# Token-column variance and reciprocal in the three LayerNorms of a two-layer decoder trunk

**Profile.** How to read it: one execution, slowest core, us unless ns; L and a number is a source line. 1 busy time by engine, 2 the same in 40 slices (tenths; PEclk the granted TensorE clock), 3 DMA queues, 4 the chain that set the end, 5 groups by cost and what they waited for, 6 DMA issues and landing times.

```text
span 1588.0 us, 22730 instructions
## 1 busy us (share of the span) xinstructions
PE 1541.3 (97%) x9009; PEld 1362.4 (86%) x9009; DVE 1120.3 (71%) x1026; ACT 922.0 (58%) x958; POOL 139.9 (9%) x183
## 2 busy tenths in 40 slices
PE   7999999899999899999899999999999999999996
PEld 7989899899999799989678888888888888888785
DVE  5546647644443635567688888888888888888987
ACT  4545444433333654444567776777777777767775
POOL 4103003300002103001400000000000000030000
PEclk9999999999999999999999999999999999999998
DMA  9736444874444345342689999999999999999981
GB/s 307 254 125 225 114 126 149 343 224 147 139 146 153 107 141 160 132 122 91 239 291 366 373 378 326 373 370 376 375 323 381 366 380 369 323 389 376 391 319 60
DMA packets 224825, 410.86 MB, mean 259 GB/s; under 512 B 8400, under 2 KB 110176, under 8 KB 223152
## 3 DMA queue, kind: packets, MB, share of 16 engines
q1 hardware_dynamic: 216848, 380.13, 68.2%
q0 software_dynamic: 7872, 29.26, 5.3%
HBM read 390.84 MB, written 20.48 MB: 259 GB/s over the span
## 4 chain that ended last, share of the span: by engine, by line
PE 90%; DVE 4%; DMA 2%; ACT 2%; issue 1%; POOL 1%; SPq 0%; POOLq 0%; ACTq 0%; DVEq 0%
PE ps L1735 12%; PE ps L1736 12%; PE ps L1737 12%; PE ps L2180 10%; PE ps L2182 10%; PE ps L2181 10%; PE ps L2164 5%; PE ps L2166 5%; PE ps L2165 5%; PE ps L2191 1%; DMA mem_v<-in_cache_mem_v_dram 1%; DMA raw<-in_w_mem_k_dram 1%; PE ps L1932 1%; PE ps L1773 1%; PE ps L1803 1%
## 5 line engine op out<-in xcount | busy, mean ns | idle before, releaser
L1205 DVE TENSOR_TENSOR low<-raw,high 128x2048 fp32r<-128x2048 f32 x264 | 603.5, 2291 | 97.9 <-ACT high L875 96.6
L875 ACT ACTIVATE high<-raw 128x2048 fp32r<-128x2048 f32 x264 | 505.9, 1918 | 207.6 <-PE ps L2182 128.1
L1215 DVE TENSOR_TENSOR low<-raw,high 128x2048 fp32r<-128x2048 f32 (+1 forms) x91 | 206.0, 2267 | 204.5 <-ACT high L868 204.4
L1735 PE MATMUL ps<-xh,high 128*128 128x320 f32 x1088 | 342.6, 315 | 7.8 <-DVE xl L1412 7.3
L1736 PE MATMUL ps<-xh,low 128*128 128x320 f32 x1088 | 337.9, 311 | 0.0
L1737 PE MATMUL ps<-xl,high 128*128 128x320 f32 x1088 | 337.8, 310 | 0.0
L2180 PE MATMUL ps<-high,xeh 128*128 128x512 f32 (+1 forms) x768 | 292.5, 381 | 2.8 <-DVE low L1205 1.9
L2182 PE MATMUL ps<-high,xel 128*128 128x512 f32 (+1 forms) x768 | 289.2, 377 | 0.0
L2181 PE MATMUL ps<-low,xeh 128*128 128x512 f32 (+1 forms) x768 | 288.3, 375 | 0.0
L868 ACT ACTIVATE high<-raw 128x2048 fp32r<-128x2048 f32 (+1 forms) x91 | 172.3, 1893 | 161.4 <-PE ps L1737 140.3
L1735 PEld LDWEIGHTS ps<-xh,high 128*128 128x128 f32 x1088 | 206.0, 189 | 16.9 <-issue 14.1
(11 more groups left out here) (357 smaller groups left out, 1651.8 us busy)
## 6 DMA issues: line engine op xcount, KB each, us to landing
raw<-in_exp_w_gate_dram SPq DMA_DIRECT2D x88, 1024.0 KB, 6.1
raw<-in_exp_w_up_dram SPq DMA_DIRECT2D x88, 1024.0 KB, 6.4
raw<-in_exp_w_down_dram SPq DMA_DIRECT2D x88, 1024.0 KB, 6.2
raw<-in_w_in_dram SPq DMA_DIRECT2D x37, 1024.0 KB, 5.4
ybuf<-zeros POOLq DMA_DIRECT2D x12, 1024.0 KB, 17.7
raw<-in_ffn_w_gate_dram SPq DMA_DIRECT2D x11, 1024.0 KB, 5.3
raw<-in_ffn_w_up_dram SPq DMA_DIRECT2D x11, 1024.0 KB, 5.3
raw<-in_w_o_dram SPq DMA_DIRECT2D x8, 1024.0 KB, 5.1
```

The source lines that it names most:

```text
L875: act.activation(high[(N_DENSE + m) % HI_RING][:, :], raw_moe[s][:, :], ACT.Copy).then_inc(hi_done, 1)
L1205: dve.tensor_tensor(low_moe[s][:, :], raw_moe[s][:, :], high[(N_DENSE + m) % HI_RING][:, :].bitcast(F32), ALU.subtract).then_inc(lo_done, 1)
L1215: dve.tensor_tensor(low[n % RING][:, cols], raw[n % RING][:, cols], high[n % HI_RING][:, cols].bitcast(F32), ALU.subtract).then_inc(lo_don ...
L1735: pe.matmul(out, wh, ah, start=first, stop=False)
```

**Timings so far.**

- median of 3 timed runs: 1588.2 us (1588.1 to 1588.96)
- the profiled execution: 1589.78 us, its span 1588.0 us
- TensorE busy: 1541.3 us, 97% of the span
- VectorE, ScalarE, GpSimd busy: 1120.3, 922.0, 139.9 us
- mean granted TensorE clock: 0.992 of full speed
- LayerNorm 0, 1, 2 in the span: about 274 to 294, 521 to 540, 764 to 779 us

**Reference program.**

```python
def _layer_norm(x, g, b):
    xf = x.astype(jnp.float32)
    mu = jnp.mean(xf, axis=-1, keepdims=True)
    var = jnp.mean(jnp.square(xf - mu), axis=-1, keepdims=True)
    y = (xf - mu) * lax.rsqrt(var + LN_EPS) * g.astype(jnp.float32) + b.astype(jnp.float32)
    return y.astype(x.dtype)
...
        xp = _layer_norm(ALPHA * xp + mix, ln1_g[l], ln1_b[l])
        xp = _layer_norm(ALPHA * xp + _ffn(xp, l, ...), ln2_g[l], ln2_b[l])
```

**Change tried.** It computes mean and mean square a second time in another layout, and the reciprocal from that.

- `token_tile` is new: with a 128-token block of a tile as the stationary operand and two columns of `mean_of` as the moving one, a product gives the mean of each token on that token's partition. Three blocks (`TOKENS`: from token 0, 128 and 192) make a tile. TensorE does this for `S1`, tile 6, tile 7 (bank `TOK_MEAN`) and `S2`, the squares of tile 6 and tile 7 (bank `TOK_SQ`).
- GpSimd's `sums` ends one tile earlier; TensorE takes tile 6 by itself, in the row layout too (three `mean_tile` into `MEAN` in place of two; the two into `VAR` go).
- The mean in rows goes out of PSUM by ScalarE, no more by VectorE. Square of the mean, difference, square root and reciprocal are done on 128x3 values.
- VectorE spreads the reciprocal over diagonal matrices, two whole and one half (`std`, identity times reciprocal times 1024), TensorE multiplies this by `mean_of` into the bank `RSTD_BANK`, and `normal` reads the reciprocal from PSUM.
- Tile 5 is centred before the first round; `KEEP_BUSY` is 2.

```diff
-        stats = [at(f"stats{i}", [P, 7, T], F32, stats_at[i]) for i in range(2)]
+        stats = [at(f"stats{i}", [P, 6, T], F32, stats_at[i]) for i in range(2)]
-        KEEP_BUSY = 7
+        KEEP_BUSY = 2
+        moments = small[:, 32:48].rearrange("p (c t) -> p c t", t=4)
+        TOKEN_MEAN, MEAN_SQ, DEV, RSTD = (moments[:, c, 0:3] for c in range(4))
...
-        MEAN, VAR = 4, 5
+        MEAN, RSTD_BANK, BUSY, TOK_SQ, TOK_MEAN = 4, 5, 3, 6, 7
+        TOKENS = (0, 128, T - 128)
...
             def sums(L):
                 st = stats[L % 2]
-                for f in range(1, KD - 1):
+                for f in range(1, KD - 2):
...
             def layer_norm(L, split, vec):
...
+                act.wait_ge(mean_mm, L + 1)
+                act.activation(stats[L % 2][:, MU, :], ps[:, MEAN, 0:T], ACT.Copy).then_inc(mean_cp, 1)
                 act.wait_ge(var_done, L + 1)
-                act.activation(std[:, :], std[:, :], ACT.Sqrt, bias=eps[:, 0:1]).then_inc(std_done, 1)
+                act.activation(DEV, DEV, ACT.Sqrt, bias=eps[:, 0:1]).then_inc(std_done, 1)
...
             def layer_norm(L, vec):
-                dve.wait_ge(mean_mm, L + 1)
-                st = stats[L % 2]
-                dve.tensor_copy(st[:, MU, :], ps[:, MEAN, 0:T]).then_inc(mean_cp, 1)
+                by_tile = lambda bank: ps[:, bank, 0:6].rearrange("p (t c) -> p t c", c=2)[:, :, 0]
+                dve.wait_ge(tok_mm, L + 1)
+                link(dve.tensor_copy(TOKEN_MEAN, by_tile(TOK_MEAN)))
+                link(dve.tensor_tensor(MEAN_SQ, TOKEN_MEAN, TOKEN_MEAN, ALU.mult))
+                dve.wait_ge(var_mm, L + 1)
+                dve.tensor_tensor(DEV, by_tile(TOK_SQ), MEAN_SQ, ALU.subtract).then_inc(var_done, 1)
                 dve.wait_ge(mean_cp, L + 1)
-                link(dve.tensor_tensor(st[:, MUSQ, :], st[:, MU, :], st[:, MU, :], ALU.mult))
-                dve.wait_ge(var_mm, L + 1)
-                dve.tensor_tensor(std[:, :], ps[:, VAR, 0:T], st[:, MUSQ, :], ALU.subtract).then_inc(var_done, 1)
                 centre_late(L, POOL_TILES)
                 dve.wait_ge(std_done, L + 1)
-                dve.reciprocal(std[:, :], std[:, :]).then_inc(rstd_done, 1)
-                dve.wait_ge(rstd_done, L + 1)
+                link(dve.reciprocal(RSTD, DEV))
+                dve.scalar_tensor_tensor(std[:, 0:NP].rearrange("p (t c) -> p t c", c=P),
+                                         ident[:, :].unsqueeze(1).to_broadcast([P, 2, P]), float(D),
+                                         RSTD[:, 0:2].unsqueeze(2).to_broadcast([P, 2, P]), ALU.mult, ALU.mult)
+                dve.tensor_scalar(std[:, NP:T], ident[:, P - NS:P], RSTD[:, 2:3], float(D), ALU.mult, ALU.mult
+                                  ).then_inc(rstd_done, 1)
+                centre_late(L, POOL_TILES + 1)
+                dve.wait_ge(rstd_mm, L + 1)
...
-                    dve.tensor_tensor(sq[:, f, :], x[:, f, :], std[:, :], ALU.mult).then_inc(normed, 1)
+                    dve.tensor_tensor(sq[:, f, :], x[:, f, :], ps[:, RSTD_BANK, 0:T], ALU.mult).then_inc(normed, 1)
...
-                    if 1 <= f < KD - POOL_TILES:
+                    if 2 <= f < KD - POOL_TILES:
                         centre_late(L, POOL_TILES + f)
...
+            def token_tile(bank, tile, first, last):
+                for t, t0 in enumerate(TOKENS):
+                    done = pe.matmul(ps[:, bank, 2 * t:2 * t + 2], tile[:, t0:t0 + P], mean_of[:, 0:2],
+                                     start=first and t == 0, stop=last and t == 2)
+                return done
+
             def layer_norm(L):
-                st, f = stats[L % 2], KD - 1
-                pe.wait_ge(summed, 6 * L + 6)
+                st = stats[L % 2]
+                pe.wait_ge(summed, 5 * L + 5)
                 mean_tile(MEAN, st[:, S1, :], True, False)
-                pe.wait_ge(sq_summed, 6 * L + 6)
-                mean_tile(VAR, st[:, S2, :], True, False)
+                token_tile(TOK_MEAN, st[:, S1, :], True, False)
+                pe.wait_ge(resid, KD * L + KD - 1)
+                mean_tile(MEAN, x[:, KD - 2, :], False, False)
+                token_tile(TOK_MEAN, x[:, KD - 2, :], False, False)
+                pe.wait_ge(sq_summed, 5 * L + 5)
+                token_tile(TOK_SQ, st[:, S2, :], True, False)
+                pe.wait_ge(squared, KD * L + KD - 1)
+                token_tile(TOK_SQ, st[:, SQ + KD % 2, :], False, False)
                 pe.wait_ge(resid, KD * L + KD)
-                mean_tile(MEAN, x[:, f, :], False, True).then_inc(mean_mm, 1)
+                token_tile(TOK_MEAN, x[:, KD - 1, :], False, True).then_inc(tok_mm, 1)
+                mean_tile(MEAN, x[:, KD - 1, :], False, True).then_inc(mean_mm, 1)
                 pe.wait_ge(squared, KD * L + KD)
-                mean_tile(VAR, st[:, SQ + f % 2, :], False, True).then_inc(var_mm, 1)
+                token_tile(TOK_SQ, st[:, SQ + (KD - 1) % 2, :], False, True).then_inc(var_mm, 1)
                 for k in range(KEEP_BUSY):
-                    mean_tile(6, st[:, S1, :], True, True)
+                    mean_tile(BUSY, st[:, S1, :], True, True)
+                pe.wait_ge(rstd_done, L + 1)
+                mean_tile(RSTD_BANK, std[:, :], True, True).then_inc(rstd_mm, 1)
```

More of the change, by code:

```diff
@@ L341, in build_trunk @@
         stats_at = (mix_at + 4 * KD * T, mix_at + 8 * 22 * T)
-        stats = [at(f"stats{i}", [P, 7, T], F32, stats_at[i]) for i in range(2)]
+        stats = [at(f"stats{i}", [P, 6, T], F32, stats_at[i]) for i in range(2)]
         S1, S2, SQ, SHIFT, MU = 0, 1, 2, 4, 5
-        MUSQ = 6
         POOL_TILES = 4
-        KEEP_BUSY = 7
+        KEEP_BUSY = 2
+        moments = small[:, 32:48].rearrange("p (c t) -> p c t", t=4)
+        TOKEN_MEAN, MEAN_SQ, DEV, RSTD = (moments[:, c, 0:3] for c in range(4))
         place["at"] = scratch_at
@@ L477, in build_trunk @@
         squared = sem("squared")
+        tok_mm = sem("tok_mm")
         var_mm = sem("var_mm")
+        rstd_mm = sem("rstd_mm")
         std_done = sem("std_done")
@@ L763, in sums @@
                         pool.wait_ge(resid, KD * L + f + 1)
-                        pool.wait_ge(summed, 6 * L + f - 1)
-                        pool.wait_ge(sq_summed, 6 * L + f - 1)
+                        pool.wait_ge(summed, 5 * L + f - 1)
+                        pool.wait_ge(sq_summed, 5 * L + f - 1)
                     pool.tensor_tensor(st[:, S1, :], x[:, 0, :] if f == 1 else st[:, S1, :], x[:, f, :], ALU.add
@@ L1009, in square @@
                     act.wait_ge(resid, KD * L + f + 1)
-                    act.wait_ge(sq_summed, 6 * L + max(f - 2, 1))
+                    act.wait_ge(sq_summed, 5 * L + max(f - 2, 1))
                 act.activation(stats[L % 2][:, SQ + f % 2, :], x[:, f, :], ACT.Square).then_inc(squared, 1)
```

**Estimate beforehand.** The prediction took TensorE, busy 97% of the span, as the bound, each LayerNorm's chain shift passing to the end: 1.7 + 2.3 + 2.2, together +6.2 us on the 1588.2 median, gave 1594.4 us, range 1589.5 to 1600.

**Effect.** About level: a run takes 0.42% more time than it did.

| | before | the change |
|---|---|---|
| median of 5 timed runs beside each other | 1588.2 us (1586.88 to 1591.28) | 1595.11 us (1593.29 to 1597.98) |
| ratio | | 1.0042, 95% interval 1.003 to 1.0054 |
| the profiled execution | 1589.78 us | 1593.29 us, span 1591.6 us |
| TensorE busy | | 1549.1 us (97%) x9087 |

What follows compares the result with a forecast made beforehand.

Steps and rivals of the forecast that it cites:

- TensorE's list bounds the difference: Last product to VectorE's difference: TensorE's products set the time, 5.7 to 5.75 us, so 1.5, 2.0 and 1.5 later.
- A token record costs 0.113: TensorE's token products: 36 records per LayerNorm at 0.113 us each, 4.07 us, taken from attention's product with 64 columns.
- GpSimd and VectorE take turns; the first round 4.4 behind the difference: Difference to first round: VectorE gets one turn per GpSimd centring, so 4.4 us against 3.30, 1.1 later.
- The first rival: Difference to first round: GpSimd does not hold VectorE up, first round 2.4 behind; 1590.6 us, no change; chance 0.20.
- Behind the first round, a total of 1.7, 2.3 and 2.2: Later rounds, with GpSimd's clearing and one centring fewer: LayerNorms 0, 1, 2 come 1.7, 2.3, 2.2 us later in all.
- The clock, "neither a gain nor a loss": TensorE's pause, broken in two by the change: counted at nothing, though 3 us at half speed cost at most 1.5 each.
- third rival: Small products cost up to 0.19 each, 1602.5 us, or clock falls once more per LayerNorm, 4.5 more, 1598.9; chance 0.19.

Runs made afterwards that it cites:

- Cols128_12_less: The change with 128 moving columns per token product, GpSimd's clearings held until both scaled tiles are written, and 12 of 36 token records left out; 1589.28 us, ratio 1.0001.
- pool_late: The change with GpSimd's four centrings held back until the reciprocal's diagonal is written; 1595.52 us, ratio 1.0037 to the kernel before.
- cols128: The change with 128 moving columns in place of two in every token product, as many records; 1594.81 us, ratio 1.0036 to the kernel before.
- cols128_late_clear: The change with 128 moving columns per token product, GpSimd's clearings held until both scaled tiles are written, and its centrings until the reciprocal is spread; 1593.81 us, ratio 1.0024.
- busy7: The change with seven unread products in place of two (KEEP_BUSY = 7); 1599.68 us, ratio 1.0068 to the kernel before.
- pool_tile6: The change with tile 6 summed by GpSimd again, as before; 1596.13 us, ratio 1.0039 to the kernel before.

**Why the prediction was right.**

Forecast 1594.4 us, measured 1595.11; the range held it, and the chance of 0.70 was on slower. Step by step:

- *TensorE's list bounds the difference.* Right: forecast 5.7 to 5.75 behind E, measured 5.76, 5.64 and, with the clock down, 7.02. Cols128_12_less shows it: 12 records fewer, 1.35 sooner.
- *A token record costs 0.113.* Nearly: 0.097 in the first sixes, 0.112 in the run of twelve. A mean product behind token records took 0.63 (274.96 to 275.59) instead of the 0.54 I charged; the two errors cancel in part. The figure of the Trainium skill (TensorE: Matmul & The Clock Gate, Back-to-back issue gap), 81 ns a matmul, is not borne out for these records: no row of them is below 0.097.
- *GpSimd and VectorE take turns; the first round 4.4 behind the difference.* The turns are right (pool_late), the sum is right (4.25, 4.38, 3.88), but it is made of other parts. I ended it with tile 5's centring behind GpSimd's fourth; that was done at 282.89, and the last wait was for the product at the low clock, 1.43 long. Without the low clock it is 3.65 (cols128): the sum was 0.75 too long and the clock made up for it, which is luck. With GpSimd held back as well it is 2.54 (cols128_late_clear), near the 2.4 forecast for an undisturbed VectorE. The first rival, that GpSimd is no obstacle, falls.
- *Behind the first round, a total of 1.7, 2.3 and 2.2.* Measured at the last rounds: 1.54, 2.24 and 2.90. LayerNorm 2 is off by 0.7 and that is the clock: with it up (cols128) the last round there ends at E + 13.46, that is +1.39, below the forecast.
- *The clock, "neither a gain nor a loss".* This is the step that failed. It fell in the middle of all three LayerNorms, as my third rival had for its cheaper half, at 4.5 us. The price was smaller: 1.7 us at the last rounds (6.7 against cols128's 5.0), which the timing itself does not resolve, and 1.5 of it cols128 gave back in the router's products. The sum came out close because the clearing in LayerNorm 0 hid part of the price and the turns had been charged too high.

**What to carry to other kernels.**

A wide elementwise operation that looks redundant (a reciprocal of 128x320 equal rows, 2.14 us) can be cheaper than the path to the narrow form: 36 records of TensorE, at 0.11 each with 2 columns or 128, cost 4 us ahead of it in each LayerNorm. When a change has separable halves, run each: here the half on tile 6 gained 3 us alone, the other lost 6 alone, and together they lost 7. And judge a shortened chain at its last round and at the products behind it, not at its first round: VectorE, taking turns with GpSimd, gave gains back in between, and TensorE at a low clock did so behind it.

**What was not expected of the hardware.**

- Token products with two moving columns were followed by a fall of the granted clock to 0.50 though TensorE's records stood back to back: it had fallen before the product into `RSTD_BANK` in every LayerNorm of the change, busy7 (where it was back by then) and pool_late, and in two of three of pool_tile6; in no run with 128 columns and as many records had it. The 128 columns cost next to no time: the difference at E + 5.74, against 5.64 where the two-column list ran at the full clock (LayerNorm 1 of the change).
- A scaling of VectorE, one wide input from SBUF, took 0.43 to 0.45 alone and up to 1.65 when GpSimd was clearing: the long ones (1.50, 1.62, 1.65) ended 0.2 us or less behind the clearing. A centring, two inputs from SBUF, was not held: 0.48 from 778.97 with the change, inside a clearing that ran from 778.36 to 780.17 (L835). The Trainium skill (SBUF — State Buffer, SBUF: two separate sides) has whichever of VectorE and GpSimd starts first hold the shared port pair for its whole instruction, if VectorE's operation runs in a 2-port mode, or has two SBUF inputs and GpSimd's reads SBUF. The centring agrees; no row shows in which mode the scaling ran.
- GpSimd's four centrings took 4.09 beside VectorE's four operations, and 3.56 (pool_late) or 3.83 (cols128_late_clear) when they began behind the two writes.
